# Scaling y on VectorE inside the second attention, and one band mask product per unit

## The diff under test

GpSimd no longer scales y. VectorE does it with eight operations of 128x512, one behind the output of the unit before in each of units 38 to 45, and the output projection waits for eight of them. In the scores of a unit, one product adds the mask for all heads (the mask is read with a stride of zero over the heads, 512 columns), where each head had its own; the scores of all heads then follow.

```diff
@@ GpSimd
             roots(120, 8, 512, group_sums)
-            g.wait_ge(rstd, 13)
-            for t in range(NT):
-                y = Y[:, t, :].rearrange("p (g d) -> p g d", g=4)
-                nc.gpsimd.tensor_tensor(y, y, ST[:, 120 + 4 * t:124 + 4 * t].rearrange(
-                    "p (h d) -> p h d", d=1).to_broadcast([P, 4, 512]), ALU.mult).then_inc(y_scaled, 1)
             g.wait_ge(pv_done, 32 + 24)
@@ VectorE, loop over units u = 32 to 55
                     scores2(u + 2)
                 if u > 32:
                     output2(u - 1)
+                if 38 <= u < 46:
+                    k = u - 38
+                    if k == 0:
+                        dve.wait_ge(rstd, 13)
+                    yv = Y[:, k // 4, (k % 4) * W:(k % 4 + 1) * W]
+                    ts_(yv, yv, ST[:, 120 + k:121 + k], None, ALU.mult).then_inc(y_scaled, 1)
@@ TensorE, scores2(u)
                 w = 256 if t else P
+                nh = len(heads)
+                mm(bank[u % 2][:, :].rearrange("p (h k) -> p h k", h=nh), IDR[:, :],
+                   MKR[:, 256 - w:256].rearrange("p (h k) -> p h k", h=1).to_broadcast([P, nh, w]), start=True,
+                   stop=False)
                 for i, h in enumerate(heads):
-                    mm(bank[u % 2][:, i * w:(i + 1) * w], IDR[:, :], MKR[:, 256 - w:256], start=True, stop=False)
                     ins = mm(bank[u % 2][:, i * w:(i + 1) * w], QT2[:, h // 2, t * P:(t + 1) * P],
-                             KT2[:, h // 4, h % 2, 0:w], start=False, stop=True)
+                             KT2[:, h // 4, h % 2, 0:w], start=False, stop=i == nh - 1)
                 ins.then_inc(sc_done, 1)
@@ TensorE, before the output projection
-            pe.wait_ge(y_scaled, 2)
+            pe.wait_ge(y_scaled, 8)
```

## What the kernel has to compute

```python
# state-space branch, behind the scan
y = y.reshape(b, s, SSM_INNER) * jax.nn.silu(z)
y_ssm = _rmsnorm(y.reshape(b, s, 4, 512), ssm_norm_g.reshape(4, 512))   # 4 groups of 512 columns
# attention: 32 query heads of 64, 8 key heads, band of 128 tokens, sinks
sc = einsum('bnqhrd,bnkhd->bnhrqk', qb, kb) * scale
sc = where(mask, sc, -inf)                # in_band: 0 <= q - k < 128
m = maximum(max(sc), sink)
e = exp(sc - m)
pr = e / (sum(e) + exp(sink - m))
y_att = einsum('bnhrqk,bnkhd->bnqhrd', pr, vb)
h = h + concatenate([y_ssm, y_att], -1) @ w_out_2
```

## Where the time went without the edit

| | before |
|---|---|
| median of 3 runs | 2284.03 us (2283.72 to 2286.37) |
| profiled execution: its own time, its span | 2284.53 us, 2282.7 us |
| PE, DVE, ACT, POOL busy, share of the span | 97%, 62%, 44%, 4% |
| PE's share of the chain that ended last | 89% |
| PE, DVE, ACT busy in 1175 to 1185 us | 10.00, 7.42, 8.32 us; granted clock 1.00 |
| PE, DVE, ACT busy in 1185 to 1195 us | 6.27, 7.32, 3.19 us; granted clock 0.74 |
| PE, DVE, ACT busy in 1195 to 1205 us | 10.00, 5.47, 6.15 us; granted clock 0.92 |

### Its profile

One profiled execution on the slowest core, in us unless ns is written; L12 is line 12 of the kernel. 1 busy time (PEld: TensorE's weight loads), 2 busy tenths in 40 slices (PEclk: granted clock), 3 DMA queues, 4 the chain that ended last, 5 costly groups with the idle time before them and its releaser, 6 DMA issues.

```text
span 2282.7 us, 30070 instructions
## 1 busy us (share of the span) xinstructions
PE 2206.8 (97%) x11346; PEld 1820.8 (80%) x11346; DVE 1414.6 (62%) x2097; ACT 1010.9 (44%) x1494; POOL 97.9 (4%) x104
## 2 busy tenths in 40 slices
PE   5999999999999999999989999999999999999998
PEld 1576888997778888888678887888888888888877
DVE  2248664646746676777666544687778777544555
ACT  3243242334545444555456443544444444443453
POOL 1000100102000120000010000000000000000000
PEclk8999999999999999999999999999999999999999
DMA  9976565543045666565501565566656665666554
GB/s 360 355 220 223 193 201 175 160 125 93 10 127 186 199 202 185 175 187 173 166 1 51 176 194 174 157 187 182 199 176 187 182 201 173 202 187 199 192 186 157
DMA packets 209368, 403.98 MB, mean 177 GB/s; under 512 B 15289, under 2 KB 23997, under 8 KB 208044
## 3 DMA queue, kind: packets, MB, share of 16 engines
q1 hardware_dynamic: 205520, 386.71, 53.5%
q0 software_dynamic: 2448, 11.39, 1.8%
q10 hardware_dynamic: 1292, 4.41, 0.5%
HBM read 397.34 MB, written 5.11 MB: 176 GB/s over the span
## 4 chain that ended last, share of the span: by engine, by line
PE 89%; DVE 5%; DMA 3%; ACT 2%; issue 1%; SPq 0%; POOL 0%; DVEq 0%; ACTq 0%
PE bank L1958 52%; PE bank L1968 18%; PE bank L1970 9%; DMA ada_ring<-in_w_ada 2%; DVE wlo L1205 1%; PE bank L2181 1%; PE bank L2078 1%; PE bank L2129 1%; PE bank L2168 1%; PE bank L2095 1%; PE bank L2243 1%; PE bank L2330 1%; DMA raw<-in_w_in 1%; PE bank L2087 1%; ACT whi L723 0%
## 5 line engine op out<-in xcount | busy, mean ns | idle before, releaser
L1958 PE MATMUL bank<-whi,xhl 128*128 128x512 f32 (+2 forms) x3776 | 1140.6, 384 | 12.1 <-DVE wlo L1205 10.4
L1205 DVE TENSOR_TENSOR wlo<-raw,whi 128x1024 fp32r<-128x1024 f32 (+2 forms) x649 | 772.7, 1204 | 508.4 <-ACT whi L723 487.8
L723 ACT ACTIVATE whi<-raw 128x1024 fp32r<-128x1024 f32 (+2 forms) x649 | 664.4, 1047 | 680.9 <-PE bank L1958 372.4
L1958 PEld LDWEIGHTS bank<-whi,xhl 128*128 128x128 f32 x3776 | 696.8, 188 | 150.8 <-DVE wlo L1205 13.6
L1958 PE MATMUL bank<-wlo,xhl 128*128 128x512 f32 (+2 forms) x1888 | 721.8, 382 | 0.0
L1968 PE MATMUL bank<-xhl,whi 128*128 128x512 f32 x1792 | 634.8, 400 | 1.7 <-DVE wlo L1205 1.3
L1970 PE MATMUL bank<-xhl,wlo 128*128 128x256 f32 x1792 | 504.0, 281 | 0.0
L1958 PEld LDWEIGHTS bank<-wlo,xhl 128*128 128x128 f32 x1888 | 355.4, 188 | 67.8
L1968 PEld LDWEIGHTS bank<-xhl,whi 128*128 128x128 f32 x1792 | 337.1, 188 | 86.6 <-DVE wlo L1205 3.0
L1970 PEld LDWEIGHTS bank<-xhl,wlo 128*128 128x128 f32 x1792 | 339.2, 189 | 0.0
L1830 DVE TENSOR_TENSOR up_x<-bank,up_x 128x256 f32<-128x256 f32 x88 | 31.2, 418 | 74.2 <-ACT up_x L730 74.2
(11 more groups left out here) (341 smaller groups left out, 1448.2 us busy)
## 6 DMA issues: line engine op xcount, KB each, us to landing
raw<-in_w_in SPq DMA_DIRECT2D x216, 512.0 KB, 4.2
raw<-in_w_up SPq DMA_DIRECT2D x176, 512.0 KB, 3.7
raw<-in_w_out SPq DMA_DIRECT2D x96, 512.0 KB, 4.7
raw<-in_w_down SPq DMA_DIRECT2D x88, 512.0 KB, 4.7
ada_ring<-in_w_ada SPq DMA_DIRECT2D x64, 512.0 KB, 10.0
gate_w<-in_w_ada SPq DMA_DIRECT2D x32, 512.0 KB, 3.9
raw<-in_w_ple_gate SPq DMA_DIRECT2D x32, 512.0 KB, 4.8
raw<-in_w_in SPq DMA_DIRECT2D x16, 384.0 KB, 3.4
```

What stands on the lines that cost most here:

```text
L723: nc.scalar.activation(whi[:, slot, 0:size], raw[:, slot, 0:size], ACT.Copy).then_inc(hi_ready, 1)
L1205: tt_(wlo[:, slot, 0:size], raw[:, slot, 0:size], whi[:, slot, 0:size].bitcast(F32), ALU.subtract).then_inc(lo_ready, 1)
L1958: ins = mm(b4[tt][:, 0:width], x[:, o:o + P], w, start=k == 0 and i == 0, stop=k == last and i == 2)
```

## Measured

Change in run time: -0.38%.

| | before | after |
|---|---|---|
| median, 7 runs each on one chip | 2284.04 us (2283.52 to 2286.37) | 2274.92 us (2273.24 to 2276.83) |
| ratio | | 0.9962 (95%: 0.9952 to 0.9972), 6.4 to 11.0 us less |
| profiled execution: its own time, its span | 2284.53, 2282.7 us | 2274.92, 2273.1 us |
| second attention, as measured below | 72.06 us | 63.44 us |

A forecast was written before the change was run, and what follows sets the result against it. TensorE was taken to set the second attention's pace, except for a mid-stage stall. Gains 6.9 + 0.3 + 1.6 less 0.2 us made 8.6, so 2284.0 - 8.6 = 2275.4 us, between 2273.2 and 2278.6.

The forecast's parts named there:

- GpSimd's scaling stalled VectorE, worth 6.9 us: Second attention, five units from 1179.04 to 1197.84 us: GpSimd scaling y makes VectorE's maxima late; removal regains nearly all 6.9 us.
- Part of the 6.9 us is TensorE's clock: Same stretch of the second attention: part of the loss is the half clock after TensorE starves (granted 0.74); no size given.
- The eight scalings on VectorE cost 0 to 0.5 us: Behind a unit's output in eight units: 0.48 us each, 3.9 in all, mostly in VectorE's idle time; 0 to 0.5 charged.
- The strongest way to slower: In eight units scaling delays the next maximum 0.48 us, TensorE falls to half clock: 2289 us; chance of slower 0.02.
- One mask product saves 0.2 us in a unit of four heads: Eight four-head units of the second attention: three weight loads go (0.33 us), product longer by 0.1; 1.6 us in all.
- It saves 0.02 us in each of the 16 units of two heads, 0.3 us: Mask product on TensorE's path, second attention: columns stay 512, one weight load goes, about 0.02 us each, 0.3 us.

## Review

### Why the prediction was right, and where a term of it was off

The prediction said 2275.4 us, from 2284.0 less 8.6; the kernel took 2274.92 us, and its second attention (the stage, from the y products ahead of the first scores to the last division) became 8.62 us shorter, from 72.06 to 63.44 us. The main cause is that GpSimd no longer holds VectorE up: with that half of the change alone the stage became 6.89 us shorter. That the whole time came within 0.5 us is partly luck. Single runs scatter by 3.6 us, and in a later series, beside the kernel before again, the changed kernel gained 7.3 us (4.8 to 10.0) and not 9.1.

**GpSimd's scaling stalled VectorE, worth 6.9 us: right.** The prediction read it from two things, the 18.80 us for five units that take 11.90 elsewhere, and a VectorE operation on two columns that began 0.06 us behind GpSimd's and lasted 3.57 us. Two GpSimd operations of the same form on an array that nobody reads any more, put into the changed kernel, brought the stall back: VectorE's operations lasted 3.57 and 2.40 us and the stage grew by 5.71 us. So it is these GpSimd operations and not a wait on y. What is held, as far as the rows show, are VectorE operations with two inputs in SBUF. Between the two long ones a reciprocal (0.17 us), the division with an input in PSUM (0.29 us) and the maximum from PSUM (0.68 us) ran at their usual length, beside GpSimd's second operation. The long ones ended as GpSimd's did: in the kernel before, GpSimd's two ended at 1189.57 us and VectorE's second long one at 1189.58; with the two GpSimd operations moved some units apart, the first began at 1186.04 and took 3.61 us, to 1189.65, and VectorE's lasted from 1186.10 for 3.57 us, to 1189.67. The Trainium skill says it this way (page "SBUF — State Buffer", section "SBUF: two separate sides"): the port pair that VectorE and GpSimd share is "an exclusive lock, not a bandwidth split", and whichever starts first has it for the whole instruction, a GpSimd operation or, against a GpSimd operation that reads SBUF, a VectorE operation with two SBUF inputs. The traces agree, with the 3.57 us beside GpSimd's 3.61 that had begun 0.06 us earlier. For the whole instruction this does not hold of every GpSimd operation: elsewhere in the kernel before, a GpSimd operation on 128x16 (the power that takes the reciprocal roots, two inputs in SBUF) lasted from 402.22 to 405.12 us, and a VectorE operation with two SBUF inputs that began at 403.02 took its usual 1.23 us inside it. Here the measurement decides: the two scalings of 128x2048 are shown to hold VectorE for their whole length, and not every GpSimd operation does.

**Part of the 6.9 us is TensorE's clock: right, and larger than the words "part of the loss" told.** The prediction gave this part no number. In the kernel before, the transposes came 3.96 us late because VectorE was held, and then 2.94 us were lost at the low clock. Windows of before, over the starvation and over what followed (from:to, length, busy PE, PEld, DVE, ACT, POOL, each with its number of instructions in brackets, then the granted clock):

```profile
1186.70:1190.98 4.28, 1.07 (x8) 0.94 (x9) 4.14 (x7) 1.16 (x6) 2.87 (x1) 0.87 0.00 0
1190.98:1196.70 5.72, 5.72 (x24) 5.36 (x25) 2.40 (x11) 3.13 (x12) 0.00 (x0) 0.50 0.00 1
```

TensorE was busy for 1.07 of 4.28 us, and the next 5.72 us ran at 0.50, 1.2 GHz. With the two GpSimd operations held some units apart TensorE was busy for 2.90 of 4.38 us in the first wait and 3.88 of 4.85 us in the second, the clock stayed at 1.00, and the loss fell to 3.1 us. That run moved the work only. So the difference of 3.78 us between together and apart is shown for the stage, in one execution of each (the whole times have 0 to 4.3 us): most of it is the clock, 2.94 us, and the other 0.84 is that two waits apart cost 1.94 + 1.18 = 3.12 us where together they made the transposes 3.96 us late.

**The eight scalings on VectorE cost 0 to 0.5 us: right, and it was 0.** With them left out the stage took 63.43 us, with them 63.42. One takes 0.48 us and stands where VectorE waits for scores; the wait fell from 0.70 to 0.31 us (the scaling begins 0.08 us before the operation ahead of it has ended), and in none of the eight units below 0.30. The room had been read as 0.94 us, in a unit of four heads; the units that got a scaling are units of two heads, and theirs was 0.70, still enough. The strongest way to slower, scalings that delay the maxima so that the low clock comes back, did not come about for that reason: the granted clock stayed at 1.00 from 1185 to 1215 us.

**One mask product saves 0.2 us in a unit of four heads: right.** The step between units went from 2.62 to 2.40 us. Mask and scores of four heads took 1.34 us between them, now 0.23 us for the mask product and 0.89 us for the scores, with the same columns in all and three weight loads less. That the loads set the pace there is the reading that fits: twelve loads 0.11 us apart are the 1.34 us, and eight of them with a mask product of 0.23 us are the 1.12. It was not tested by itself. The estimate was 1.6 us for eight units, the traces show 1.7.

**It saves 0.02 us in each of the 16 units of two heads, 0.3 us: wrong.** The prediction had no row for this term. The units are 2.38 us apart before and after. The columns are as many as before: a head's mask product of 256 columns stood for 0.12 us on the chain, and the one of 512 stands for 0.23. So the time there follows the columns, and the weight load that went had cost nothing. The term was small, and the sum was met by luck: the hidden scalings gave back 0.2 of it and the four-head units 0.1.

With the mask products merged alone the stage became 2.09 us shorter, 0.36 more than the units of four heads explain. That kernel has the stall, and its stretch at the low clock lost 2.58 us and not 2.94; as the stall is gone in the full change, this part can't be had twice.

### What to carry to other kernels

GpSimd, busy for 4% of the span, can still hold up the chain: look for tiny VectorE operations (two columns) that last microseconds, and see whether they end with a large GpSimd operation on SBUF. Such work belongs on the engine that waits in the same loop, in front of its longest wait, if it is shorter than that wait (0.48 against 0.70 us here); if it must stay on GpSimd, cut and spread it, since here the same two operations cost the stage 6.9 us back to back and 3.1 us apart. Merge products that share their weights where the pieces are narrow (four of 128 columns: 0.22 us saved a unit), and expect little where they are wide (two of 256: nothing).

### What the runs showed of the hardware that I had not expected

- The delay of TensorE by the two GpSimd operations together was the same 3.96 us in three kernels (before, mask products merged alone, GpSimd busy on other data), but the loss at the low clock after it was 2.94, 2.58 and 1.78 us. The windows show where the difference lies. From the late transposes on, the granted clock was 0.50 for all of 5.72 us in the first, 0.52 on average over 5.19 us in the second and 0.60 over 4.13 us in the third, that is about 5.7, 5.0 and 3.3 us at half clock, and half of each is near the loss. In the wait just ahead, with TensorE busy for 1.07 to 1.09 us in each, it was 0.87, 0.81 and 0.99: in the third the clock fell only as TensorE came back to work. Why it falls and rises at other moments after the same idle time is not shown.
- Beside GpSimd's second operation VectorE ran at its normal pace with one input in PSUM and one in SBUF (a division, 0.29 us) and with a single input (a reciprocal from SBUF, 0.17 us; a maximum from PSUM, 0.68 us).
- VectorE can hold GpSimd up as well. In the kernel before, a small GpSimd operation on 128x4 began at 514.47 us together with VectorE's operations of two SBUF inputs, about 1.2 us each, and took 1.29 us; the same operation on 128x8, twice as many columns, took 0.20 us at 1180.38.
- The scaling, one SBUF input and a column as scale, took 0.48 us for 512 columns, while a product of two arrays of that size in SBUF, y and the gate, took 0.69 us. Whether GpSimd would hold the scaling up too was not tried: no scaling fell beside a GpSimd operation.
